# Attention weights of all twelve units of a group turned through VectorE blocks and DRAM, with interleaved queries and three pair buffers

### What does this kernel compute?

```python
    for layer in range(DEPTH):
        h = rms_norm(x, norm_g)
        proj = jnp.einsum('bsd,dc->bsc', h, w_in)
        # B: differential attention, per head
        s = jnp.einsum('bhtqd,bhtkd->bhtqk', q, k) * scale
        p = jax.nn.softmax(s, axis=-1)
        w = p[:, :, 0] - lam * p[:, :, 1]
        o_b = jnp.einsum('bhqk,bhke->bhqe', w, v)
        # C: windows (128, 1), (512, 4), (2048, 16), merged by their softmax denominators
        s = jnp.where(valid, s, -1e30)
        o_c = jnp.einsum('gbhs,gbhsd->bhsd', wts, outs)
        # merge
        z = jnp.einsum('bsgw,gwd->bsgd', y, w_branch)
        mixed = jnp.sum(sigmoid(merge) * z, axis=2)
        x = x + jnp.einsum('bsd,de->bse', mixed, w_out)
    return rms_norm(x, final_norm_g)
```

### What was edited?

All twelve units are scaled by ScalarE, turned in 32x32 blocks by VectorE into one of three pair buffers, sent to DRAM and brought back two units (a pair) at a time, six pairs per group in place of two. TensorE's transposes and ScalarE's copies out of PSUM are gone. A block of queries now takes every second token of 256, so that two blocks of a pair interleave in the buffer; sends write whole rows, brings read pieces of 256 elements. The mask, the products with the values and the store of C follow this layout. The product of B with the values waits for the two first pairs to be back, that of C for the four others.

```diff
-VIA = list(range(4,8))
-BY_PE = [u for u in range(12) if u not in VIA]
-PAIRS = len(VIA) // 2
+UNITS = 12
+PAIRS = UNITS // 2
+PAIR_BUFFERS = 3
+ROWS_AHEAD = 2 * P + 1
...
+def query_block(t, b):
+
+    first = 2 * P * (b // 2) + b % 2
+    return t[:, first:first + 2 * P - 1:2]
+
+
+def rows_past(b):
+
+    return 2 * P * (b // 2) + b % 2
...
-        lmask = sb("lmask", [P, 2 * S - P])
+        lmask = sb("lmask", [P, S + ROWS_AHEAD])
         gmask = sb("gmask", [P, 2, P], U32)
+        pair_spare = sb("pair_spare", [P, 2, 2, S])
...
-        back = sig("back", PAIRS * 64)
+        back_b = sig("back_b", 2 * 64)
+        back_c = sig("back_c", 4 * 64)
...
-            return t.rearrange("p n s -> p (n s)").rearrange("p (c k n j) -> p k c n j", c=4, k=QB, n=2)[:, :, :, n, :]
-
-        def paired(t):
-
-            return t.rearrange("p k s -> p (k s)").rearrange("p (m k e) -> p m k e", m=2, k=QB)
+            return t.rearrange("p n s -> p (n s)").rearrange("p (c k j n) -> p k c j n", c=4, k=QB, n=2)[:, :, :, :, n]
+
+        def by_pair(t):
+
+            return t.rearrange("p k s -> p (k s)").rearrange("p (m a e) -> p m a e", m=2, a=4)
+
+        def keys_of(t, k):
+
+            return t.rearrange("p k s -> p (k s)").rearrange("p (a k e) -> p a k e", a=8, k=QB)[:, :, k, :]
+
+        def in_eighths(t):
+
+            return t.rearrange("p (a e) -> p a e", a=8)
 
         def pair_buffer(m):
 
-            return group[:, 8:10, :] if m == 1 else w
...
-        def weights_used(G, u):
-
-            return turned_32.at(G, VIA.index(u) + 1) if u in VIA else w_ready.at(G, BY_PE.index(u) + 1)
-
-        def w_free(G, u):
-
-            if u in VIA:
-                m = VIA.index(u) // 2
-                return sent[m - 2].at(G, 16) if m >= 2 else turn_done.at(G, len([n for n in BY_PE if n < u]))
-            return turn_done.at(G, BY_PE.index(u - 2) + 1)
+            return (w, pair_spare[:, 0, :, :], pair_spare[:, 1, :, :])[m % PAIR_BUFFERS]
...
             def send(G, m):
 
                 sp.wait_ge(*turned_32.at(G, 2 * m + 2))
-                sp.dma_start(turned_d[m, :, :, :].rearrange("x p j -> p x j"), pair_buffer(m)[:, :, :].rearrange("p n s -> p (n s)").rearrange(
-                    "p (x j) -> p x j", j=64)).then_inc(sent[m].sem, 16)
+                sp.dma_start(turned_d[m, :, :], pair_buffer(m)[:, :, :].rearrange("p n s -> p (n s)")).then_inc(sent[m].sem, 16)
 
             def bring(G, m):
 
-                u = VIA[2 * m]
-                if u == 4:
+                if m == 2:
                     sp.wait_ge(*c_parts.at(G, 1))
                     apart(sp)
+                if m == 4:
+                    sp.wait_ge(*out_done.at(G, 3))
+                    apart(sp)
                 sp.wait_ge(*sent[m].at(G, 16))
-                weights = paired(wt1 if u < 8 else wt)
+                weights = by_pair(wt1 if m in (2, 3) else wt)
                 for c in range(4):
-                    sp.dma_start(weights[32 * c:32 * c + 32, u % 4 // 2, :, :].rearrange("i k (a j) -> i (k a) j", j=64),
-                                 turned_d[m, QB * c:QB * c + QB, :, :].rearrange("x (a i) j -> i (x a) j", i=32)).then_inc(back.sem, 16)
+                    sp.dma_start(weights[32 * c:32 * c + 32, m % 2, :, :],
+                                 turned_d[m, :, :].rearrange("(a i) (c e) -> i c a e", a=4, c=4)[:, c, :, :]).then_inc((back_b if m < 2 else back_c).sem, 16)
...
                         unit(L, i * GU + (4 + j), arrival(4 + j)[0])
+                        if j == 14:
+                            send(L * NG + i, 0)
                         if j == 15:
-                            send(L * NG + i, 0)
+                            bring(L * NG + i, 0)
                     send(L * NG + i, 1)
-                    bring(L * NG + i, 0)
                     bring(L * NG + i, 1)
+                    send(L * NG + i, 2)
+                    bring(L * NG + i, 2)
+                    send(L * NG + i, 3)
+                    bring(L * NG + i, 3)
+                    send(L * NG + i, 4)
+                    bring(L * NG + i, 4)
+                    send(L * NG + i, 5)
+                    bring(L * NG + i, 5)
...
                     def exp(j):
                         act.wait_ge(*max_ready.at(G, j + 1))
                         if j >= 4:
-                            act.wait_ge(*weights_used(G, unit_of(j - 4)))
+                            act.wait_ge(*turned_32.at(G, unit_of(j - 4) + 1))
                         src, k = (score[j % 2][:, :], 1.0) if j < 8 else (sneg[:, j % 2, :], -1.0)
                         act.activation(probs[:, j % 4, :], src, ACT.Exp, bias=negmax[:, j:j + 1], scale=k,
                                        accum_out=sums[:, j:j + 1]).then_inc(exp_done.sem, 1)
 
-                    def turned(u):
-                        act.wait_ge(*turn_done.at(G, BY_PE.index(u) + 1))
-                        if u == 8:
-                            act.wait_ge(*out_done.at(G, 3))
-                        part = wt[:, :, u * P:u * P + P] if u < 4 else paired(wt)[:, u % 4 // 2, :, u % 2 * P:u % 2 * P + P]
-                        act.activation(part, turn[u % 2][:, :].rearrange("p (k q) -> p k q", k=QB),
-                                       ACT.Copy).then_inc(wt_ready.sem, 1)
-
                     def scale(u):
 
                         j = 2 * u if u < 4 else u + 4
-                        act.wait_ge(*rs_ready.at(G, VIA.index(u) + 1))
+                        act.wait_ge(*rs_ready.at(G, u + 1))
                         act.activation(probs[:, j % 4, :], probs[:, j % 4, :], ACT.Copy, scale=rs[:, j:j + 1]).then_inc(scaled.sem, 1)
...
                     for u in range(4):
                         exp(2 * u + 2)
                         exp(2 * u + 3)
+                        scale(u)
                         if u == 0:
                             high_parts(1)
                             act.wait_ge(*out_done.at(G, 1))
                             act.activation(mbank[:, :], obank[:, :], ACT.Square).then_inc(sq_done.sem, 1)
                             act.activation(sq_high, obank[:, :], ACT.Square).then_inc(sq_high_done.sem, 1)
-                        turned(u)
-                        if u == 0:
                             copy_high(1)
                             tanh_gate(2, "cg")
                         if u == 1:
                             copy_low(1)
                         if u >= 2:
                             merge_gate(u - 2)
+                    scale(4)
+                    exp(10)
+                    scale(5)
+                    exp(11)
+                    scale(6)
+                    exp(12)
+                    scale(7)
+                    exp(13)
                     act.wait_ge(*out_done.at(G, 3))
                     act.activation(sqb[:, :], obank[:, :], ACT.Square).then_inc(sq_done.sem, 1)
                     act.wait_ge(*out_done.at(G, 2))
                     act.activation(sq_high, obank[:, :], ACT.Square).then_inc(sq_high_done.sem, 1)
-                    scale(4)
-                    exp(10)
-                    scale(5)
-                    exp(11)
                     merge_gate(2)
-                    scale(6)
-                    exp(12)
-                    scale(7)
-                    exp(13)
+                    scale(8)
+                    exp(14)
+                    scale(9)
+                    exp(15)
+                    scale(10)
+                    scale(11)
+                    merge_gate(3)
                     act.wait_ge(*out_done.at(G, 2))
                     grp.did(act.activation(rr[:, 0, :], mbank[:, :], ACT.Ln, bias=cst[:, 0:1]))
                     act.wait_ge(*out_done.at(G, 4))
                     grp.did(act.activation(rr[:, 1, :], obank[:, :], ACT.Ln, bias=cst[:, 0:1]))
                     grp.last()
                     act.activation(rr[:, :, :], rr[:, :, :], ACT.Exp, scale=-0.5).then_inc(r_done.sem, 1)
-                    turned(8)
-                    turned(9)
-                    merge_gate(3)
-                    exp(14)
-                    exp(15)
-                    turned(10)
                     merge_gate(4)
-                    turned(11)
                     merge_gate(5)
...
-                            dve.tensor_tensor_reduce(sneg[:, j % 2, :], score[j % 2][:, :], lmask[:, S - P - P * b:2 * S - P - P * b], -1.0, 3.0e38,
+                            dve.tensor_tensor_reduce(sneg[:, j % 2, :], score[j % 2][:, :], lmask[:, ROWS_AHEAD - rows_past(b):S + ROWS_AHEAD - rows_past(b)], -1.0, 3.0e38,
...
-                    def weights(u):
-                        if u < 4:
-                            if u >= 2:
-                                dve.wait_ge(*w_free(G, u))
-                            a, c = 2 * u, 2 * u + 1
-                            dve.wait_ge(*exp_done.at(G, c + 1))
-                            grp.did(dve.reciprocal(rs[:, a:a + 2], sums[:, a:a + 2]))
-                            grp.last()
```

(147 more changed lines are left out.)

1 line of the change is left out of this document (removed).

### What does the profiler show before the change?

The page is one execution under the profiler, slowest core; times in us unless marked ns, Lnnn a source line. Parts: engine busy times, 40 slices in busy tenths (PEclk is TensorE's granted clock), DMA queues, the critical chain, the costliest instruction groups (busy, mean ns, idle before and its releaser), DMA issues.

```text
span 1215.0 us, 17501 instructions
## 1 busy us (share of the span) xinstructions
PE 1193.5 (98%) x5764; PEld 975.3 (80%) x5764; DVE 701.6 (58%) x1077; ACT 442.5 (36%) x800; POOL 836.4 (69%) x598
## 2 busy tenths in 40 slices
PE   7999999999999999999999999999999999999997
PEld 5887888788878887788888778887888788777886
DVE  6676328632763375687558852484257434749853
ACT  6425523552354146100253463246314531450011
POOL 5787367737773877688849863976388548856881
PEclk9999999999999999999999999999999999999998
DMA  6333623453344335474234362526252615265621
GB/s 245 99 110 115 183 97 112 130 149 104 112 145 125 121 95 169 151 277 156 92 144 139 101 177 78 159 85 179 75 171 79 198 54 155 91 185 211 231 78 70
DMA packets 119950, 165.39 MB, mean 136 GB/s; under 512 B 73696, under 2 KB 77280, under 8 KB 119520
## 3 DMA queue, kind: packets, MB, share of 16 engines
q1 hardware_dynamic: 96960, 119.83, 30.9%
q10 hardware_dynamic: 22944, 44.98, 11.6%
HBM read 122.83 MB, written 25.17 MB: 122 GB/s over the span
## 4 chain that ended last, share of the span: by engine, by line
PE 94%; DVE 3%; issue 1%; DMA 0%; ACT 0%; POOLq 0%; ACTq 0%; POOL 0%; DVEq 0%
PE proj L1252 56%; PE proj L1356 10%; PE turn L1499 4%; PE score L1499 3%; PE score L1409 2%; PE mbank L1426 2%; PE obank L1426 2%; PE score L1410 2%; PE turn L1419 2%; PE mbank L1499 2%; PE obank L1499 2%; PE proj L1270 1%; PE obank L1445 1%; PE mbank L1244 1%; DVE yl L1163 1%
## 5 line engine op out<-in xcount | busy, mean ns | idle before, releaser
L501 POOL TENSOR_TENSOR wl<-raw_w,wh 128x512 fp32r<-128x512 f32 x352 | 504.9, 1455 | 31.7 <-POOL wh L492 31.7
L1252 PE MATMUL proj<-hh,wh 128*128 128x512 f32 x1016 | 400.8, 394 | 0.5 <-DVE big L1190 0.5
L492 POOL TENSOR_SCALAR wh<-raw_w 128x1024 fp32r<-128x1024 f32 x176 | 217.6, 1236 | 266.7 <-issue 94.1
L1252 PE MATMUL proj<-hh,wl 128*128 128x512 f32 x1016 | 396.4, 390 | 0.0
L1252 PE MATMUL proj<-hl,wh 128*128 128x512 f32 x1016 | 395.9, 390 | 0.0
L1252 PEld LDWEIGHTS proj<-hh,wh 128*128 128x128 f32 x1016 | 190.8, 188 | 40.3 <-issue 1.3
L1252 PEld LDWEIGHTS proj<-hh,wl 128*128 128x128 f32 x1016 | 190.7, 188 | 40.3
L1252 PEld LDWEIGHTS proj<-hl,wh 128*128 128x128 f32 x1016 | 190.9, 188 | 38.4
L612 ACT ACTIVATE six<-big 128x512 f32<-128x512 f32 x23 | 14.4, 626 | 194.2 <-DVE big L1190 194.2
L1001 DVE TENSOR_TENSOR group<-big,group 128x512 f32<-128x512 f32 x24 | 37.5, 1615 | 71.8 <-ACT big L709 71.4
L1041 DVE CUSTOM_DVE_ANT_0 six<-score,lmask 128x512 f32<-128x512 f32 x64 | 42.6, 683 | 57.5 <-PE score L1410 57.5
(11 more groups left out here) (246 smaller groups left out, 1948.7 us busy)
## 6 DMA issues: line engine op xcount, KB each, us to landing
raw_w<-weights SPq DMA_DIRECT2D x175, 512.0 KB, 3.3
gate_scratch<-gstage ACTq DMA_DIRECT2D x48, 256.0 KB, 2.4
six<-gate_scratch ACTq DMA_DIRECT2D x16, 768.0 KB, 4.8
big<-big ACTq DMA_DIRECT2D x64, 128.0 KB, 4.3
yh<-yh ACTq DMA_DIRECT2D x64, 128.0 KB, 2.4
big<-turn_scratch SPq DMA_DIRECT2D x64, 128.0 KB, 3.2
turn_scratch<-w SPq DMA_DIRECT2D x8, 512.0 KB, 4.2
turn_scratch<-group SPq DMA_DIRECT2D x8, 512.0 KB, 3.3
```

The costliest lines, as they stand in the source:

```text
L492: pool.tensor_scalar(wh[:, slot, :, :], src, 1.0, 1.0, ALU.mult, ALU.mult).then_inc(pool_high.sem, 1)
L501: ins = pool.tensor_tensor(wl[:, slot, half, :], src[:, half, :], wh[:, slot, half, :].bitcast(F32), ALU.subtract)
L1252: last = pe.matmul(dst, a[:, slot, k, :], b[:, k, :], start=(k == 0 and a is wh and b is hh), stop=(k == KT - 1 and a is wl))
```

### How fast was the old version?

| | before |
|---|---|
| time, median of three (lowest, highest) | 1217.06 us (1216.42, 1217.47) |
| time of the profiled execution | 1216.84 us |
| its span, granted clock | 1215.0 us, 0.997 |
| TensorE busy | 1193.5 us (98%) |
| VectorE busy | 701.6 us (58%) |
| ScalarE busy | 442.5 us (36%) |
| POOL busy | 836.4 us (69%) |
| TensorE in the chain that ended last | 94% |
| DMA packets; of these under 512 B | 119950; 73696 |

### What was expected?

TensorE sets the time and must await DMA trips queued in SyncE's program order. The C product starts 8.5 us later per group, net of transposes, x8 = +68 us, giving 1284 us, range 1257 to 1310.

### Did it help?

Change in run time: +11.2%.

The changed kernel takes 1352.86 us (median of six, 1350.18 to 1356.41) where the kernel before takes 1216.78: a ratio of 1.112, 95% interval 1.1099 to 1.1141. That is 136 us more. The prediction had 68 us more, and a range up to 1310 us.

What follows compares the result with a forecast made beforehand.

Steps and rivals of the forecast that it cites:

- the 8.5 and 68: C product starts near 384.5 instead of 376.0: +8.5 us per group net of transposes, +68 us in eight groups.
- The main cause: TensorE awaits DMA latency through the SyncE queue: some 8 us per group before B's product, 3.5 us before C's.
- The step that failed: On TensorE between its two waits: 3.4 us of B products, then 72 matmuls (16.5 us), ready at 381.3.
- A second step that failed: VectorE and ScalarE do about as much as before: 0.71 us block transpose and a scaling for a scaling and copy.
- Transposes: On TensorE, one unit's transposes cost about 0.45 us; removing eight units' in eight groups saves 29 us.
- The send that was awaited: Second send in the SyncE queue, behind the group's last weight load ending at 353.8: 3.3 us to landing.
- The wait ahead of C: Four more pairs at 5.9 us each land by 385; TensorE, ready at 381.3, waits 3.5 us per group.
- The rival of the prediction: Sends and brings land so early that TensorE never waits; only 29 us of transposes remain: 1188 us; chance of faster 0.06.

Runs made afterwards that it cites:

- The best orders: Changed kernel with SyncE queue reordered, two value products later, exponentials first, two sends ahead of waiting brings: 1209.9 us; with two filling steps also moved: 1208.76 us.
- the kernel of 1221.3 us: Changed kernel with SyncE queue reordered, the value products later on TensorE, row maxima and exponentials ahead of other work: 1221.31 us, ratio 1.0043.

### Why was the prediction right in its direction and wrong in its size?

The prediction said slower by 68 us, for the reason that TensorE would wait for weights on their way through DRAM; it became 136 us. Its terms, 7.8 and 3.5 us of waits per group less eight transposes of 0.45 us, make 7.7 us per group or 62 us in all; the 8.5 and 68 that it wrote come from start times in one group, where two of the eight transposes lay ahead of its first row. Point by point:

- **The main cause.** TensorE waits for the turned weights to come back: 74.4 us in eight groups ahead of the product of B and 27.6 us ahead of that of C, 102 us of the 136. It was predicted, as 8 and 3.5 us per group; measured were 9.3 and 3.5. These waits are for the most part not the price of the trip but of its place: in the group that was read, the second pair of weights lay ready for 6 us before its send went out, behind a bring and a weight load of the same queue. With the same transfers only issued in another order by the SyncE queue (sends ahead of the brings and weight loads that hold them up) the kernel took 1256.3 us and the waits came to 35.3; with the two products also moved behind more of TensorE's other work, 1228.2 us and 12.8.
- **The step that failed: the products were carried over at their old 3.4 us.** The sum took a wait to cost its own length only. But in the wait TensorE's granted clock falls from 1.00 to 0.50, and the product behind it, eight matmuls for B and sixteen for C of 592 to 598 ns before, runs at some 900 ns each in the mean (median 1061): 35.2 us in all. With 440 useless matmuls put into the waits the matmuls took 598 ns again and the kernel, doing more work, was 35.7 us faster, 1317.2 us. No term stood for this, and it is half of the 68 us by which the prediction fell short.
- **A second step that failed: VectorE and ScalarE at nothing.** The prediction took their work as equal, a scaling and a transpose for a scaling and a copy. The amount is about equal, VectorE's busy time even fell from 701.6 to 677.3 us, but the order is a longer chain: exponential, reciprocal, scaling on ScalarE, transpose on VectorE, and only then the buffer for the next exponentials and VectorE's next row maxima. TensorE's score products waited 15.6 us for exponentials where 2.1 us were waited before; the stretch in front of these grew by 16.9 us. Some 6 us more lie ahead of other score products, behind filling steps; of these 2.6 are waits for row maxima. That the order of the chain makes these waits is read from the traces. Putting the row maxima ahead of other work, alone, took 10 us off (1343.0 us), 3.9 of it by shorter waits for pairs.
- **Transposes.** 29 us were predicted as removed; the traces show 27.3 us from start to start. This term was right.
- **The send that was awaited.** Taken as landing in 3.3 us, it needed 5.9 us in the group that was read, with a weight load and the end of the bring before in flight; the next send, with a bring alone beside it, needed 3.4. That is the step from 8 to 9.3 us. The cause is read from one trace, no run took the load away. The Trainium skill, "DMA: Bandwidth & Descriptors", Latency and other measured facts, says that the access latency of HBM rises with its load; the trace agrees in direction, 5.9 against 3.4 us for two sends of the same size, but it doesn't tell a longer access from transfers that share the DMA engines.
- **The wait ahead of C was right in part by luck.** The last pair was taken to land four full rounds of 5.9 us behind the second, 23.7 us; in the group that was read the C product began 25.6 us behind the B product. The queue stood idle for 3.5 us per group until VectorE had turned the ninth and tenth unit (27.8 us in eight times), which the prediction didn't have. TensorE came as much later, 22.1 in place of 19.9 us behind the start of the B product, mostly because that product ran at the lower clock. So the difference stayed 3.5 us.
- **What didn't matter.** The interleaved layout: with queries and products read in a row and all waits kept, the kernel took 1348.9 us against 1352.9, with overlapping intervals.

The sum with measured sizes: 102.0 waits for pairs, 35.2 slower products, 16.9 ahead of the score product, less 27.3 for transposes, gives 126.8 of the 133.6 us between the two traces. The 6.3 us that the last filling steps ahead of score products take more than before leave 0.5 us open. Against its own terms the prediction was thus short by 12 us in the waits, 35 in the products behind them, 23 ahead of score products and 1.5 in the transposes.

The rival of the prediction, that only the gain of the transposes would be left (1188 us), was not reached by any order tried. The best orders took 1208.8 and 1209.9 us, 0.5% faster than the kernel before. What the second of them still waits for is not DRAM, 2.4 us, but exponentials, row maxima and sums, 20.9 us. That VectorE's and ScalarE's chain sets the pace of these steps is read from the traces, and from two runs that gave it other numbers of filling steps between score products and took 1210.8 and 1208.8 us; a kernel with less work in that chain wasn't run.

### What carries over to other kernels?

When work is moved from a saturated engine to a trip through memory, write down for each arrival what stands ahead of it in its queue and what the consumer has in front of it. Place issues so that no wait for a landing holds back a send that is ready, and price every wait of TensorE twice: its length, and what may run behind it at half the clock (here 35 us behind 102 us of waits). Equal busy time on the helping engines does not mean equal time: count the steps between one score product and the next that depend on each other.

### What did the runs show that was not expected?

- Useless matmuls can pay: 440 of them in the waits, 102 us of busy time, shortened the run by 35.7 us (1352.9 to 1317.2 us), because the granted clock stayed at its upper level (0.994 in the mean of the run, 0.951 without them).
- A wait of the same length doesn't always cost the clock: in the kernel with the old layout, TensorE waited 3.2 to 3.7 us ahead of three C products that then ran at 1.00 (3.6 us each), where a wait of 3.5 us in the changed kernel left the C product at 0.55 (6.5 us).
- The same 198.87 MB of transfers took 1348.6 us of span in one order and 1210.3 in another, 147 and 164 GB/s. With the queue's order alone changed, sends of 512 KB took 3.5 and 5.9 us to landing in the medians of their two groups.
- VectorE's addition of two 128x512 maps takes 0.75 us, but in the kernel of 1221.3 us it took 1.83 to 1.98 us the eight times that it ran beside POOL's subtraction that makes the low parts of queries and keys, and 1.38 to 1.39 us the eight times that it ran beside POOL's step that makes the high part of a weight tile. Beside the second half of POOL's work on a weight tile alone it kept its 0.75 us. In the changed kernel it took 0.75 to 1.10 us, at times 0.75 beside the high part too. That the two slow each other was not tested by a run.
